# A mixture-of-experts stage whose blocks add weighted rows onto the residual in DRAM

## The edit

The router stores its residual rows to DRAM (`h`, 17 tiles, the last a spare one) and keeps no copy. The product of one-hot matrices is made twice, for the token of each slot (`sid`) and for its gate (`w_slot_of`); unused slots point to the spare rows. The expert blocks multiply by the gate as they leave PSUM, and GpSimd adds each block's rows onto the rows of `h` by an indirect accumulating DMA; each such DMA is issued after the one before has landed. `y_slots`, its zero fill and its gathers are gone; the last stage loads `h` by 16 plain DMAs into 16 buffers, and VectorE does one pass per tile.

```diff
 # mixer, SyncE
+            for spare in (t["xn2"][TILES], t["h"][TILES]):
+                sp.dma_start(spare, zeros[:, :].unsqueeze(1).to_broadcast([P, D_MODEL // P, P])).then_inc(zeros_stored, 16)
...
-                    for k in range(ZERO_BLOCKS // TILES):
-                        sp.dma_start(at(t["y_slots"], c * (ZERO_BLOCKS // TILES) + (FULL_BLOCKS + k)),
-                                     zeros[:, :].unsqueeze(1).to_broadcast([P, D_MODEL // P, P])).then_inc(zeros_stored, 16)
...
 # router, SyncE
                 sp.dma_start(at(t["xn2"], i), xn[p].rearrange("q k p -> q (k p)")).then_inc(xn_free[p], 16)
+                sp.dma_start(at(t["h"], i), h[p]).then_inc(h_stored[p], 16)
                 if within(i, 2):
-                    sp.wait_ge(h_kept, i + 1)
+                    sp.wait_ge(h_stored[p], (j + 1) * 16)
                     sp.dma_start(h[p], at(t["x"], i + 2)).then_inc(x_loaded[p], 16)
...
 # experts, SyncE
+                    sp.wait_ge(w_loaded[s], j * 48 + 1)
                     load(e, s)
...
+            sp.wait_ge(y_done, 1)
+            for i in range(NT):
+                sp.dma_start(sums[:, i, :], t["h"][i]).then_inc(got[i], 16)
             for i in range(NT):
                 sp.wait_ge(o_ready, i + 1)
-                sp.dma_start(t["out"][i], sums[:, i % RING, 0:D_MODEL]).then_inc(o_stored[i % RING], 16)
+                sp.dma_start(t["out"][i], sums[:, i, :]).then_inc(o_stored, 16)
...
 # experts, GpSimd
+            pool.wait_ge(hot_ready, 1)
+            for p in range(2):
+
+                pool.indirect_dma_start(h_rows, bass.IndirectOffsetOnAxis(ap=cur_y[0][:, 0:1], axis=0),
+                                        pos_hot[:, 0:KT, :].rearrange("p i q -> p (i q)").bitcast(F32), None,
+                                        compute_op=ALU.add).then_inc(yb_free[p], 16)
+                pool.wait_ge(yb_free[p], 16)
...
             def body(b, j, q):
+                p = (1 + q) % 2
                 pool.wait_ge(xt_ready, b)
                 gather(b + (XG - 1), ring(j, q, XG - 1)[0])
 
+                pool.wait_ge(ya_out, b)
+                pool.wait_ge(yb_out, b + 1)
+                pool.wait_ge(yb_free[p], (j * 2 + (1 + q) // 2) * 16 + 16)
+                pool.tensor_tensor(cur_y[1 - p][:, :], sid[:, bass.ds(b - 1, 1)], c["zero_i"][:, :],
+                                   ALU.add).then_inc(pool_seq, 1)
+                pool.wait_ge(pool_seq, 1)
+                pool.sem_clear(pool_seq)
+                pool.indirect_dma_start(h_rows, bass.IndirectOffsetOnAxis(ap=cur_y[1 - p][:, 0:1], axis=0), yb[1 - p],
+                                        None, compute_op=ALU.add).then_inc(yb_free[1 - p], 16)
...
 # experts, ScalarE
-                nc.scalar.activation(yb[1 - p][:, 0:512], bank[5][:, :], ACT.Copy).then_inc(ya_out, 1)
-                act.wait_ge(yb_out, b)
-                act.wait_ge(ya_out, b)
-                act.dma_start(at(t["y_slots"], b - 1), yb[1 - p][:, :]).then_inc(yb_free[1 - p], 16)
-
+                nc.scalar.activation(yb[1 - p][:, 0:512], bank[5][:, :], ACT.Copy,
+                                     scale=w_slot_of[:, bass.ds(b - 1, 1)]).then_inc(ya_out, 1)
...
 # experts, TensorE
+            pe.wait_ge(blk_w_ready, TOP_K)
+            for i in range(TOP_K * NT):
+                mm = nc.tensor.matmul(bank[4][:, 0:NB], pos_hot[:, i, :].bitcast(F32), blk_w[:, i, :], start=(i == 0),
+                                      stop=(i == TOP_K * NT - 1))
+            mm.then_inc(w_of_ready, 1)
...
                 pe.wait_ge(hT_out, b)
+                pe.wait_ge(yb_out, b)
                 for half in range(2):
...
 # experts, VectorE
-                step(TT(blk_hot[:, k * NT:(k + 1) * NT, :], c["iota_b"][:, :].unsqueeze(1).to_broadcast([P, NT, NB]),
+                part = slice(k * NT, (k + 1) * NT)
+                link(TT(blk_w[:, part, :], c["iota_b"][:, :].unsqueeze(1).to_broadcast([P, NT, NB]),
                         blk_f[k][:, :].unsqueeze(2).to_broadcast([P, NT, NB]), ALU.is_equal))
+                step(TT(blk_tok[:, part, :], blk_w[:, part, :], c["tok"][:, :].unsqueeze(2).to_broadcast([P, NT, NB]),
+                        ALU.mult))
...
-            nc.vector.tensor_copy(sid[:, 0:NB], bank[7][:, 0:NB]).then_inc(sid_ready, 1)
+            link(TS(unused[:, :], bank[7][:, 0:NB], 0.0, c["spare"][:, 0:1], ALU.is_equal, ALU.mult))
+            STT(sid[:, 0:NB], bank[7][:, 0:NB], -1.0, unused[:, :], ALU.add, ALU.add).then_inc(sid_ready, 1)
+            for k in range(TOP_K):
+                part = slice(k * NT, (k + 1) * NT)
+                TT(blk_w[:, part, :], blk_w[:, part, :], wt[k][:, :].unsqueeze(2).to_broadcast([P, NT, NB]),
+                   ALU.mult).then_inc(blk_w_ready, 1)
+            v.wait_ge(w_of_ready, 1)
+            nc.vector.tensor_copy(w_slot_of[:, :], bank[4][:, 0:NB]).then_inc(w_of_out, 1)
...
-                nc.vector.tensor_copy(yb[1 - p][:, 512:], bank[6][:, :]).then_inc(yb_out, 1)
+                TS(yb[1 - p][:, 512:], bank[6][:, :], w_slot_of[:, bass.ds(b - 1, 1)], None, ALU.mult).then_inc(yb_out, 1)
...
-                link(STT(a, a, wt[0][:, i:i + 1], h_all[:, i, :], ALU.mult, ALU.add))
-                STT(a, b, wt[1][:, i:i + 1], a, ALU.mult, ALU.add).then_inc(sum_ready, 1)
...
+                v.wait_ge(got[i], 16)
+                v.wait_ge(frs_ready, i + 1)
+                STT(sums[:, i, :], sums[:, i, :], frs[:, i:i + 1], gf[:, :], ALU.mult, ALU.mult).then_inc(o_ready, 1)
```

More of the change, by code:

```diff
@@ L60 @@
 BLOCKS = (SEQ * TOP_K + N_EXPERTS * (P - 1)) // P + 3
-FULL_BLOCKS = SEQ * TOP_K // P
 NB = BLOCKS - 2
-ZERO_BLOCKS = BLOCKS - 2 - FULL_BLOCKS
 LEVEL_GROUPS = [([0, 1], (3, 5)), ([2, 3], (6, 7)), ([4, 5], (3, 5)), ([6, len(LEVELS)], (6, 7))]
@@ L326, in _ @@
             sp.wait_ge(yT_stored, 16 * CHUNKS)
-            sp.wait_ge(zeros_stored, 16 * ZERO_BLOCKS)
+            sp.wait_ge(zeros_stored, 16 * 2)
         @block.gpsimd
@@ L1069, in _, with router_phase @@
             chunk_program(v, mix)
-def router_phase(nc, t, c, h_all, logits):
+def router_phase(nc, t, c, logits):
     ctx = ExitStack()
@@ L1102, in router_phase @@
         y_hi_out, y_lo_out, o1_ready, o_ready = c["y_hi_out"], c["y_lo_out"], c["o1_ready"], c["o_ready"]
-        h1_ready, h_ready, h_kept = sem("h1_ready"), sem("h2_ready"), sem("h2_kept")
+        h1_ready, h_ready = sem("h1_ready"), sem("h2_ready")
+        h_stored = [sem(f"h2_stored{p}") for p in range(2)]
         ss_ready, rs_ready, xn_ready = sem("ss2_ready"), sem("rs2_ready"), sem("xn2_ready")
@@ L1142, in _ @@
                 sp.wait_ge(xn_free[p], 1 + 16 * TILES // 2)
+                sp.wait_ge(h_stored[p], 16 * TILES // 2)
         @block.gpsimd
@@ L1169, in constants @@
                                                        ("iota_b", [[1, NB]], 0, 0), ("iota_p", [[1, P]], 0, 0),
-                                                       ("tok", [[P, TILES]], 0, 1)):
+                                                       ("tok", [[P, TILES]], 1, 1), ("spare", [[0, 1]], SEQ + 1, 1)):
                     width = pattern[0][1]
@@ L1283, in _ @@
             normed(0, 0, 0)
-            kept(0, 0, 0)
             def body(i, j, p):
@@ L1294, in body, with experts_phase @@
                 nc.vector.tensor_tensor(dst, bank[6][:, 0:N_GROUPS + N_EXPERTS], br[:, :], ALU.add).then_inc(lg_free, 1)
-                if within(i, 1):
-                    kept(i + 1, j + p, 1 - p)
             tiles(v, body)
             v.wait_ge(lg_free, TILES + 1)
-def experts_phase(nc, t, c, h_all, logits):
+def experts_phase(nc, t, c, logits):
     ctx = ExitStack()
@@ L1317, in experts_phase @@
         w_slot = w_all[:, :, :].rearrange("p (s m) f -> p s (m f)", s=SLOTS)
-        sums = region[:, 0:RING * 2 * D_MODEL].rearrange("p (r d) -> p r d", r=RING)
+        sums = region[:, 0:NT * D_MODEL].rearrange("p (i d) -> p i d", i=NT)
         rest = region[:, SLOTS * 3 * w_size:SLOTS * 3 * w_size + 4 * D_MODEL].rearrange("p (b d) -> p b d", d=D_MODEL)
@@ L1356, in experts_phase @@
         y_start = c["region_start"] + 4 * (SLOTS * 3 * w_size + 2 * D_MODEL)
-        pos_hot = place(nc, xg_start, [("pos_hot", TOP_K * NT * P, F32R)])["pos_hot"].rearrange("p (i q) -> p i q", q=P)
-        blk_hot = place(nc, y_start, [("blk_hot", TOP_K * NT * NB, F32R)])["blk_hot"].rearrange("p (i b) -> p i b", b=NB)
+        pos_hot = sb("pos_hot", [P, TOP_K * NT, P], F32R)
+        blk_tok = place(nc, y_start, [("blk_tok", TOP_K * NT * NB, F32R)])["blk_tok"].rearrange("p (i b) -> p i b", b=NB)
         chosen = place(nc, y_start + 4 * 2 * NT * E, [("chosen", NT * E, F32R)])["chosen"]
@@ L1363, in experts_phase @@
         sid = sb("sid", [P, NB + XG], I32)
+        unused = sb("unused", [P, NB])
+        blk_w, w_slot_of = sb("blk_w", [P, TOP_K * NT, NB]), sb("w_slot_of", [P, NB])
         cur = [sb(f"cur{r}", [P, 1], I32) for r in range(XG)]
-        fsq, gf = xg_all[:, 0, :], xg_all[:, 1, :]
```

(95 more changed lines are left out.)

15 lines of the change are left out of this document (removed).

## What the kernel has to compute

```python
gate = jax.nn.softmax(top_v, axis=-1) * p_sel            # two weights per token
slot = (pad_end - padded)[s_exp] + rank_in_expert         # each expert's list padded to blocks of 128
def run_block(args):                                      # one block: 128 slots of one expert
    tok, e = args
    xb = x_pad[tok]                                       # [128, 1024]
    hb = jax.nn.silu(xb @ w_gate[e]) * (xb @ w_up[e])     # [128, 256]
    return hb @ w_down[e]                                 # [128, 1024]
y_slots = y_blocks.reshape(-1, dm)[slot]
y = jax.ops.segment_sum(y_slots * s_w[:, None], s_tok, num_segments=n_tok)
...
h = h + y
return rmsnorm(h, final_norm_g)
```

## The kernel as it stood

| | before |
|---|---|
| time, median of 3 | 2168.21 us |
| span of the profiled execution | 2169.8 us |
| PE busy over the span | 1989.1 us (92%) |
| DVE, ACT, POOL busy | 938.1, 532.0, 217.4 us |
| DMA, read and written in HBM | 189.64 MB, 67.11 MB |
| start of the span to the experts' first gate/up matmul | 1517.2 us |
| `y_slots<-zeros` stores in the mixer | 32 of 512 KB |
| `y_slots<-region` stores in the blocks | 47 of 512 KB |

### Its profile

The page is one execution under the profiler, slowest core; times in us unless marked ns, Lnnn a source line. Parts: engine busy times, 40 slices in busy tenths (PEclk is TensorE's granted clock), DMA queues, the critical chain, the costliest instruction groups (busy, mean ns, idle before and its releaser), DMA issues. The chain is left out here.

```text
span 2169.8 us, 30682 instructions
## 1 busy us (share of the span) xinstructions
PE 1989.1 (92%) x10950; PEld 1512.3 (70%) x10951; DVE 938.1 (43%) x2479; ACT 532.0 (25%) x987; POOL 217.4 (10%) x328
## 2 busy tenths in 40 slices
PE   7999999999999999999999599993999999999920
PEld 6776777667776777677766478883777777777710
DVE  0455455545564555545554644445122122222247
ACT  1332233232332233223322522210111111111112
POOL 3000000000000000000000300011011011011056
PEclk9999999999999999999999699995999999999965
DMA  8011011101111011101100333327598865867266
GB/s 304 11 40 39 1 40 40 40 7 33 40 40 36 5 40 40 39 1 40 40 30 1 126 120 116 116 87 281 204 371 309 304 243 199 299 237 259 89 235 258
DMA packets 93133, 258.13 MB, mean 119 GB/s; under 512 B 10394, under 2 KB 43236, under 8 KB 80756
## 3 DMA queue, kind: packets, MB, share of 16 engines
q1 hardware_dynamic: 74324, 188.61, 24.2%
q0 software_dynamic: 11952, 43.52, 5.8%
q10 hardware_dynamic: 6768, 24.64, 2.8%
HBM read 189.64 MB, written 67.11 MB: 118 GB/s over the span
## 5 line engine op out<-in xcount | busy, mean ns | idle before, releaser
L587 PE MATMUL bank<-region,xnT 128*128 128x512 f32 (+1 forms) x1360 | 515.8, 531 | 0.0
L580 PEld LDWEIGHTS bank<-xnT,region 128*128 128x128 f32 x3264 | 381.9, 197 | 13.8 <-issue 7.7
L587 PEld LDWEIGHTS bank<-region,xnT 128*128 128x128 f32 x1360 | 232.4, 191 | 226.8 <-issue 222.1
L580 PE MATMUL bank<-xnT,region 128*128 128x128 f32 x3264 | 384.9, 280 | 3.3 <-DMA region<-w_in 3.3
L1567 PE MATMUL bank<-region 128*128 x1536 | 343.3, 382 | 5.5 <-DVE region L1696 5.5
L1567 PEld LDWEIGHTS bank<-region 128*128 128x128 f32 x1536 | 294.4, 192 | 66.4 <-issue 28.1
L1590 PE MATMUL bank<-region,hidT 128*128 x376 | 173.7, 605 | 0.0
L1704 DVE TENSOR_TENSOR hid<-silu_gate,bank 128x256 f32<-128x256 f32 x48 | 20.2, 421 | 321.5 <-ACT silu_gate L1500 321.5
L982 DVE COPY_PREDICATED aT<-lmask,bank 128x128 f32<-128x128 uint8 (+1 forms) x256 | 75.4, 355 | 186.9 <-PE bank L735 183.7
L1590 PEld LDWEIGHTS bank<-region,hidT 128*128 128x128 f32 x376 | 67.6, 189 | 70.7 <-issue 67.5
L882 DVE SCALAR_TENSOR_TENSOR conv_acc<-conv_in,vec,conv_acc 128x128 f32<-128x128 f32 x408 | 111.6, 347 | 1.2
(11 more groups left out here) (273 smaller groups left out, 2458.1 us busy)
## 6 DMA issues: line engine op xcount, KB each, us to landing
region<-w_gate SPq DMA_DIRECT2D x32, 1024.0 KB, 8.1
region<-w_up SPq DMA_DIRECT2D x32, 1024.0 KB, 10.7
region<-w_down SPq DMA_DIRECT2D x32, 1024.0 KB, 12.7
y_slots<-region ACTq DMA_DIRECT2D x47, 512.0 KB, 9.0
y_slots<-zeros SPq DMA_DIRECT2D x32, 512.0 KB, 5.5
region<-w_in SPq DMA_DIRECT2D x7, 2048.0 KB, 18.0
yT_dram<-conv_tanh SPq DMA_DIRECT2D x17, 512.0 KB, 2.8
x_in<-x SPq DMA_DIRECT2D x16, 512.0 KB, 6.2
```

Of the source, the lines that this page charges most:

```text
L580: mm = nc.tensor.matmul(dst[:, i * P:(i + 1) * P], w_in[:, k, col + i * P:col + (i + 1) * P], xnT[:, k, :], start=(k == 0), stop=(k == KT ...
L587: mm = nc.tensor.matmul(dst, xnT[:, k, :], w_in[:, k, col:col + width], start=(k == 0), stop=(k == KT - 1))
```

## Timing with the edit

Change in run time: -1.6%.

| | before | after |
|---|---|---|
| time, median of 4 runs | 2169.59 us (2167.36 to 2174.46) | 2134.23 us (2133.23 to 2137.82) |
| ratio | | 0.9841, 95% interval 0.9826 to 0.9856 |
| span of the profiled execution | 2169.8 us | 2132.3 us |
| DVE, ACT, POOL busy | 938.1, 532.0, 217.4 us | 888.3, 536.6, 268.3 us |
| HBM read, written | 189.64, 67.11 MB | 181.26, 60.82 MB |

What follows compares the result with a forecast made beforehand. The prediction took TensorE to bound the expert stage until its last matmul, with the gain in the tail behind it: 2168 - 35 (tail) + 7 (before the first block) = 2140 us. It predicted 2142 us, range 2126 to 2192.

Steps and rivals of the forecast that it cites:

- the tail: After the last down matmul: one row loaded and one stored per token, about 60 us, so 35 us less.
- the stage before the first block: Ahead of the first block: two more VectorE passes and 32 more matmuls cost 7 us, net.
- the accumulating transfer: In the block loop: about 9 us, with roughly 2 us of index copy and issue just fitting into 11.5 us.
- The reading that failed: Tail before the change: two rows gathered and one stored per token, 25 MB at about 345 GB/s.
- about 9 us from the last matmul to the first load: Start of the new tail: evacuation, index copy and last accumulating transfer come first, about 9 us.
- 48 us plus 3: Rest of the new tail: 16.8 MB at about 345 GB/s, 48 us, plus some 3 us of latency and final landing.
- mostly hidden: Ahead of the first block: the two spare adds on GpSimd overlap most of the added VectorE passes and matmuls.
- the prediction's rival: Block loop: read-modify-write of 10.5 us, blocks every 12.5 us, 47 us lost, about 2188 us; slower by over 0.2%: 0.25.
- The router, forecast as neutral: Router: its added stores and the residual copies it loses are off TensorE's path; no term in the sum.

## Review

### Why the prediction was right, and where its steps were off

Forecast were 2142 us and a faster kernel; measured were 2134.23 us against 2169.59, ratio 0.9841 (0.9826 to 0.9856). The sum forecast 28 us less, 35 were measured. The direction and the place were right; one reading of the trace was wrong, and three terms were mis-sized (the tail, the stage before the first block, the accumulating transfer). That the sum came within 8 us is partly luck: the tail gave 7.6 us more than forecast and the stage before the first block took 3.8 us of it back.

**The main cause.** The tail behind the last matmul fell from 95.3 to 52.6 us of the profiled spans, 42.6 us, more than the whole gain. The tail before was not bound by its bytes alone: three limits lay close together, and the change lowered all of them. Per tile of 128 tokens they were GpSimd's issue of two indirect DMAs with its two small operations (4.53 us), the exchange between VectorE and GpSimd (4.24 us) and the bytes (1.57 MB at 415 GB/s, 3.8 us). With plain loads in place of the gathers alone the kernel before took 10.3 us less; with one VectorE pass left out alone, 7.7 us less; with both, 25.3 us less, with the DMA engines at 411 to 419 GB/s through almost the whole tail (with plain loads alone they had 414 to 416 GB/s only at first, while the loads ran ahead, then 391 and 233). The rest is bytes: a load of 8.4 MB more in the changed kernel's tail cost 22.3 us. The two sides nearly meet: the kernel before with both edits has a tail of 70.0 us, the changed kernel with the bytes put back one of 73.5 us.

A smaller part of the tail's gain lies outside these three. In the kernel before VectorE's first pass of the tail waited until 2092.49, 18.0 us after the last matmul, for the load of the final norm's vector, issued at 2085.20 behind the first gathers. The change also moves this load to the start of the expert phase (1474.9), and its wait is gone. The first pass that scales a tile for the output (L1741), which both kernels have, begins 14.1 us after the last matmul instead of 23.8; in these 9.7 us are also the two passes that are gone. What the move of the load gives alone was not tried. By an estimate it is about 2 us, since GpSimd, whose first small operation of the tail came at 2096.42, was busy with gathers until 2094.58 in any case. The kernel with plain loads had this load out earlier too (2079.76), so part of its 10.3 us is this and not the gathers' issue.

**The reading that failed: "it gathers two rows per token and stores one, 25 MB at about 345 GB/s".** The prediction took the rate of the tail before for the rate of the DMA engines. It was the pace of GpSimd: two gathers and a store per tile are 1.57 MB, and in 4.53 us that makes 347 GB/s. The DMA share of 0.97 in that window looks full, but the same view has 1.03 where the bytes are the limit. One window of the tail before, then two of the changed kernel's tail (us, busy of PE, PEld, DVE, ACT, POOL, clock, DMA share, GB/s):

```profile
2110.00:2130.00 20.00, 0.00 (x0) 0.00 (x0) 16.26 (x13) 4.60 (x8) 17.52 (x19) 0.50 0.97 343
...
2098.00:2110.00 12.00, 0.00 (x0) 0.00 (x0) 8.67 (x7) 10.78 (x19) 11.45 (x14) 0.50 1.03 413
2110.00:2122.00 12.00, 0.00 (x0) 0.00 (x0) 8.43 (x8) 3.02 (x6) 10.95 (x13) 0.50 1.03 419
```

In the Trainium skill, the page "DMA: Bandwidth & Descriptors" has in its section "Specifications" a fabric ceiling of 435 GB/s and an HBM limit per core of about 358 GB/s, half of a stack's 716; this kernel runs on one core, and the 413 to 419 GB/s measured here lie well above the second figure and near the first.

**The tail's term, 60 us forecast, 52.6 measured.** Its first part, about 9 us from the last matmul to the first load, was right: 8.6 us, 6.1 of them the last accumulating transfer. The rest was put at 48 us plus 3 and took 44.0 us (2088.28 to 2132.3), since the bytes moved at 415 and not 345 GB/s once they were the limit: 16.8 MB take 40.4 us at that rate. So for the kernel after, the forecast had the right limit with too low a rate; the larger error is in why the kernel before took 95 us.

**"7 us, net" for the stage before the first block: 10.8 us measured.** The prediction counted 32 more matmuls like the 32 of the token table. They are 64 instructions, as the gates are multiplied in float32 and not in float32r, and take 13.9 us instead of 7.2. The spare adds were said to be mostly hidden. They were hidden, but only behind those matmuls: they held the first gather back, which landed at 1516.1, 2.8 us before the matmuls were through. Had the matmuls taken 7.2 us, the gather would have set the start, and the stage would have cost an estimated 8 us (10.8 - 2.8). With the gate products and the spare adds both left out, that stretch was 46.2 us, as before the change (46.0). The two added VectorE passes cost next to nothing, as the 16 one-hot operations beside each of them became shorter (3.2 instead of 4.2 us for 16) with one scalar instead of two.

**The accumulating transfer, "about 9 us, which just fits": it fitted, but with 10.2 us.** The block loop took 556.7 us against 557.4. But in 28 of 47 blocks GpSimd waited for the previous transfer, and 1.0 us of index copy and 10.2 us of transfer stand against a period of 11.53 us. That the blocks kept TensorE's pace owes something to luck: the prediction's rival, a transfer of 10.5 us that would lose 47 us, was 0.3 us away by its transfer time. It overstated the loss, since it charged 2 us for index copy and issue, of which the issue (1.6 us) is already inside the 10.2 us; by these rows 10.5 us would just have filled the period. In the Trainium skill, the page "Collectives: The Full Stack", section "The bandwidth ceiling: the fold count and why AG ≠ RS ≠ AR", says that an adding DMA step is dear for its two source reads, not for the addition. The trace agrees in direction: with nothing beside it the last accumulating transfer landed after 6.1 us, and the last plain store of the same 512 KB before the change after 2.65 us. How much of that is the indirect addressing was not tried; the first two indirect gathers of the tail before, of the same size and without an addition, landed after a median of 4.8 us.

**The router, forecast as neutral.** The expert stage began 5.0 us earlier in the profiled run. With the 32 zero stores of the mixer put back, the changed kernel took 2135.96 us against 2134.23, within its spread, and the start of the expert stage lay between 1466.2 and 1472.2 us in eight traces. So no gain there is shown.

### What to carry to other kernels

A DMA rate read from a stretch is that stretch's pace, not the engines' ceiling; before a gain is worked out from bytes, divide the bytes of one iteration by its period and see which engine has no gaps in it. Where several limits of a stage lie as close together as 4.53, 4.24 and 3.8 us per tile, single edits give little (10.3 and 7.7 us here) and their joint effect more (25.3 us), so a change that moves work out of all of them at once can be worth more than its parts let expect. Serial accumulating DMAs can hide fully under a compute-bound loop, but the check is transfer time under load against the period: here 11.2 of 11.5 us.

### What the runs showed of the hardware that was not expected

- GpSimd operations on a 128x1 column that begin during one of VectorE's two-input passes over 128x1024 take three to seven times as long: 1.24 us for the add and 1.61 us for the power, against 0.18 and 0.56 us otherwise. In these rows such an add ends 0.04 to 0.06 us after the pass during which it began, whether it took 0.42, 0.92 or 1.24 us. With plain loads in the kernel before, the pair took 2.85 us per tile beside VectorE's two other passes (2.56 us) and so set the pace. In the Trainium skill, the page "GPSIMD Engine Reference", section "Specifications", has the two engines share their SBUF interfaces, with contention where a VectorE instruction has two SBUF inputs; the passes here have two, and the trace agrees. The changed kernel's tail shows it too, two instructions that run side by side:

```profile
2103.57 1.28 DVE L1741 SCALAR_TENSOR_TENSOR region<-region,frs,gf 128x1024 f32<-128x1024 f32 x1 [0.51 <-POOL frs L1483]
2103.70 1.56 POOL L1483 TENSOR_TENSOR frs<-fms,mhalf 128x1 f32<-128x1 f32 x1
```

- The issue of an indirect DMA held GpSimd for 0.94 to 0.97 us in most gathers and for 1.6 us when it accumulates. A gather's issue that began during a VectorE pass took 2.0 us (2116.59, with 1.1 us of the pass left); the next one (2118.91) began 0.05 us ahead of a pass and took 0.94 us, though that pass ran beside it. So what counts in these rows is the pass that is running when the issue begins.
- 512 KB of accumulation by rows landed 6.0 to 11.1 us after issue, median 10.2 us, at a DMA share of 0.77 to 0.96 between 1600 and 2000. Beside it the gathers took 8.6 us instead of 5.0, while the three parts of the weight loads landed in 4.9, 7.3 and 11.9 us (8.0, 10.7 and 12.6 before, beside plain stores).
